# A two-block sequence model on one core: order of the gate stage, placement of two sums of squares, and form of a reduction

**Profile.** One profiled execution on the slowest core, in us unless ns is written; L12 is line 12 of the kernel. 1 busy time (PEld: TensorE's weight loads), 2 busy tenths in 40 slices (PEclk: granted clock), 3 DMA queues, 4 the chain that ended last, 5 costly groups with the idle time before them and its releaser, 6 DMA issues.

```text
span 1368.2 us, 22288 instructions
## 1 busy us (share of the span) xinstructions
PE 1293.6 (95%) x9198; PEld 1184.9 (87%) x9198; DVE 817.2 (60%) x1199; ACT 640.2 (47%) x953; POOL 113.3 (8%) x101
## 2 busy tenths in 40 slices
PE   6989999999999999789999999988899998999997
PEld 6968888888899889689999989987789998999996
DVE  5784554444786746676655677657644566644444
ACT  6354544343566535443444456544145454544443
POOL 0220000000001212140001000104210000000000
PEclk9998999999999999899999999999999999999999
DMA  9535677777565252244444454452004554455540
GB/s 313 186 123 177 217 254 258 265 270 246 186 203 165 65 180 93 94 150 133 159 143 139 160 164 124 124 154 93 1 1 156 184 184 155 157 186 188 187 145 31
DMA packets 164571, 219.46 MB, mean 160 GB/s; under 512 B 5401, under 2 KB 135287, under 8 KB 164343
## 3 DMA queue, kind: packets, MB, share of 16 engines
q1 hardware_dynamic: 162610, 215.88, 48.5%
q10 hardware_dynamic: 1860, 2.16, 0.5%
HBM read 216.19 MB, written 1.05 MB: 159 GB/s over the span
## 4 chain that ended last, share of the span: by engine, by line
PE 76%; DVE 9%; issue 6%; ACT 4%; DVEq 2%; DMA 2%; ACTq 1%; POOL 1%; POOLq 1%; SPq 0%
PE bank L535 21%; PE bank L537 20%; PE bank L536 20%; DVE w_lo L526 2%; PE bank L820 2%; PE bank L598 2%; PE bank L808 1%; PE bank L1313 1%; PE bank L1291 1%; ACT w_hi L517 1%; PE bank L1298 1%; DVEq L2168 1%; DMA arena<-in_vec_rows 1%; PE bank L828 1%; DVE arena L2208 1%
## 5 line engine op out<-in xcount | busy, mean ns | idle before, releaser
L526 DVE TENSOR_TENSOR w_lo<-w_raw,w_hi 128x1024 fp32r<-128x1024 f32 (+1 forms) x350 | 423.7, 1251 | 191.3 <-ACT w_hi L517 185.5
L535 PE MATMUL bank<-act_hi,w_hi 128*128 128x256 f32 x1744 | 504.3, 289 | 18.9 <-DVE act_lo L2132 6.5
L536 PE MATMUL bank<-act_lo,w_hi 128*128 128x256 f32 x1744 | 497.8, 285 | 0.0
L537 PE MATMUL bank<-act_hi,w_lo 128*128 128x256 f32 x1744 | 497.5, 285 | 0.0
L517 ACT ACTIVATE w_hi<-w_raw 128x1024 fp32r<-128x1024 f32 (+1 forms) x350 | 348.7, 1040 | 109.7 <-PE bank L537 87.4
L535 PEld LDWEIGHTS bank<-act_hi,w_hi 128*128 128x128 f32 x1744 | 339.0, 194 | 34.0 <-issue 21.3
L536 PEld LDWEIGHTS bank<-act_lo,w_hi 128*128 128x128 f32 x1744 | 339.2, 194 | 0.9 <-issue 0.5
L537 PEld LDWEIGHTS bank<-act_hi,w_lo 128*128 128x128 f32 x1744 | 338.9, 194 | 0.0
L535 PE MATMUL bank<-w_hi,side_hi 128*128 128x512 f32 (+1 forms) x392 | 153.0, 390 | 0.5 <-DVE w_lo L526 0.5
L537 PE MATMUL bank<-w_hi,side_lo 128*128 128x512 f32 (+1 forms) x392 | 149.6, 382 | 0.0
L536 PE MATMUL bank<-w_lo,side_hi 128*128 128x512 f32 (+1 forms) x392 | 149.6, 382 | 0.0
(11 more groups left out here) (323 smaller groups left out, 1505.6 us busy)
## 6 DMA issues: line engine op xcount, KB each, us to landing
w_raw<-in_w_in SPq DMA_DIRECT2D x40, 1024.0 KB, 5.8
w_raw<-in_w_up SPq DMA_DIRECT2D x32, 1024.0 KB, 5.5
w_raw<-in_w_down SPq DMA_DIRECT2D x32, 1024.0 KB, 5.0
w_raw<-in_w_mod SPq DMA_DIRECT2D x24, 1024.0 KB, 5.2
w_raw<-in_w_ffn_in SPq DMA_DIRECT2D x22, 1024.0 KB, 5.1
w_raw<-in_w_gate SPq DMA_DIRECT2D x20, 1024.0 KB, 5.1
w_raw<-in_w_ffn_out SPq DMA_DIRECT2D x11, 1024.0 KB, 4.9
w_raw<-in_w_out SPq DMA_DIRECT2D x8, 1024.0 KB, 7.4
```

What stands on the lines that cost most here:

```text
L526: nc.vector.tensor_tensor(wlo[:, slot, 0:n], raw[:, st.slot(name), n * half:n * (half + 1)], whi[:, slot, 0:n].bitcast(F32), ALU.subtract) ...
L535: nc.tensor.matmul(o, ahi, bhi, start=start, stop=False, skip_group_check=True)
L536: nc.tensor.matmul(o, ahi, blo, start=False, stop=False, skip_group_check=True)
L537: return nc.tensor.matmul(o, alo, bhi, start=False, stop=stop, skip_group_check=True)
```

**Timings so far.**

- Median of 3 runs: 1373.5 us (1370.04 to 1374.02)
- The profiled execution's own time: 1370.04 us
- Its span: 1368.2 us
- TensorE (PE) busy: 1293.6 us (95%)
- VectorE (DVE) busy: 817.2 us (60%)
- ScalarE (ACT) busy: 640.2 us (47%)
- GpSimd (POOL) busy: 113.3 us (8%)
- Chain that ended last: PE, DVE, ACT: 76%, 9%, 4%

**Reference program.**

```python
def rmsnorm(x, g):
    xf = x.astype(jnp.float32)
    y = xf * lax.rsqrt(jnp.mean(xf * xf, axis=-1, keepdims=True) + EPS)
    return (y * g.astype(jnp.float32)).astype(x.dtype)

def modulate(t, gain, shift, scale):
    return rmsnorm_2(t, gain) * (1 + scale) + shift

# first_block, each of 2 layers ends with (x: 256 tokens x 1024):
#   hn = rmsnorm(h, norm3[i])
#   gate = sigmoid(hn @ w_gate[i])
#   h = h + gate * (p[i] @ w_ple[i])
# after the last layer: x = rmsnorm(h, final_norm)
# second_block begins with: h = modulate(x, norm1_g, shift, scale); projections of h
```

**Change tried.**

- The sums of squares of both layers (three in each): one reduction over a view with the tile index innermost replaces three additions.
- Gate stage: the matmul of norm 3's sum goes behind gate column 1 instead of column 0. The splits of chunks 49 to 52 move in the lists of VectorE and ScalarE: 49 goes ahead of the sum of squares, 50 ahead of the root, 51 behind `gated(0)`, and 52 behind `gate_in(3)` and ahead of `gated(3)`. The steps of the next layer's input move too.
- Behind the last layer: the weighted squares for the second block's first norm go to a tensor of their own (`pre_x`), made by GpSimd for tiles 0 to 5 and by VectorE for tiles 6 and 7, and are summed with ones. The plain squares for the final norm are made by one ScalarE instruction once all of `h` is done, and are summed after the weighted ones.

```diff
                     for i in range(2):
                         turn_rows(pe, (layer, f"h3{2 * c + i}"), 2 * c + i, down_rows, 2 * c + i)
                 for c in range(4):
-                    if c == 1:
+                    if c == 2:
                         ssq("ssq3", 3, banks.claim(pe, (layer, "ssq3"), 3))
                     b = banks.claim(pe, (layer, f"gate{c}"), c)
                     project(pe, (layer, 48 + c), lambda m: (b, T * m), KT, all_hi, all_lo,
...
                     mm = nc.tensor.matmul(ps[b][:, 0:T], ones, src[:, k, :], start=k == 0, stop=k == KT - 1)
                 full(mm, b)
-            sums = C("norm1"), C("final")
-            for tiles_of in (range(6), range(6, KT)):
-                for b in sums:
-                    for k in tiles_of:
-                        pe.wait_ge(S("sq_tiles"), k // 2 + 1)
-                        weight = final_g[:, 1, k:k + 1].broadcast_to([P, P]) if b == sums[0] else ones
-                        mm = nc.tensor.matmul(ps[b][:, 0:T], weight, h_sq[:, k, :], start=k == 0, stop=k == KT - 1)
-                    if k == KT - 1:
-                        full(mm, b)
+            b = C("norm1")
+            for k in range(KT):
+                if k % 2 == 0:
+                    if k < 6:
+                        pe.wait_ge(S("post_sq"), k // 2 + 1)
+                    else:
+                        pe.wait_ge(S("post_sq_end"), 1)
+                mm = nc.tensor.matmul(ps[b][:, 0:T], ones, pre_x[:, k, :], start=k == 0, stop=k == KT - 1)
+            full(mm, b)
+            sum_tiles(C("final"), h_sq, "sq_tiles", 0, KT)
             n_tiles = len(lat_tiles)
             left = [0]
...
                 project(pe, ("post", l), lambda m: (b, T * m), KT, all_hi, all_lo,
                         (lambda f: pe.wait_ge(S("merged_act"), f + 1)) if c == 0 else None)
                 l += 1
-            sum_tiles(C("norm2"), pre_x, "sq_tiles", 4, 2)
+            sum_tiles(C("norm2"), pre_x, "sq_tiles", 1, 2)
             nff = FF2 // 256
             def ffn_out(j, l):
...
                 pe.wait_ge(S("ffo_dve"), c + 1)
                 for i in range(2):
                     turn_rows(pe, f"h5{2 * c + i}", 2 * c + i, ffo_rows, 2 * c + i)
-            sum_tiles(banks.claim(pe, "final2", 4), pre_x, "sq_tiles", 8, 2)
+            sum_tiles(banks.claim(pe, "final2", 4), pre_x, "sq_tiles", 5, 2)
             for half in range(2):
                 for t in range(TT):
                     c = 2 * half + t
...
                     if c == 1:
                         split_hi(act, chunk(layer, 49))
                 square_tiles()
-
+                split_hi(act, chunk(layer, 50))
                 def next_input(c):
                     if layer + 1 < DEPTH:
-                        if c == 2:
-                            done(51)
                         norm_hi("n1", LV, lambda k: wait("h1_ready", k // 2 + 1, 4) if k % 2 == 0 else None,
                                 range(2 * c, 2 * c + 2), in_hi)
-                    else:
-                        wait("h1_ready", c + 1, 4)
-                        two = slice(2 * c, 2 * c + 2)
-                        nc.scalar.activation(h_sq[:, two, :], h[:, two, :], ACT.Square).then_inc(S("sq_tiles"), 1)
                 b = W("ssq3")
                 rms(b, T, 1.0 / D, rstd[:, :]).then_inc(S("rstd_3"), 1)
-                split_hi(act, chunk(layer, 50))
                 for c in range(4):
+                    if c == 3:
+                        split_hi(act, chunk(layer, 52))
                     wait("gate_in", c + 1, 4)
                     nc.scalar.activation(update[c], update[c], ACT.Sigmoid).then_inc(S("gate_out"), 1)
-                    if c == 3:
-                        ln_exp_tables()
-                    next_input(c)
-                    if c < 2:
-                        split_hi(act, chunk(layer, 51 + c))
+                    if c == 0:
+                        split_hi(act, chunk(layer, 51))
+                    elif c < 3:
+                        next_input(c - 1)
+                ln_exp_tables()
+                done(51)
+                next_input(2)
+                next_input(3)
             W = full
             bank = banks.bank
             done = lambda l: act.wait_ge(pieces_done, st.pieces(("post", l), 1))
             nxt = lambda l: split_hi(act, ("post", l + 1)) if ("post", l + 1) in st.split else None
+            act.wait_ge(S("h1_ready"), 4 * DEPTH)
+            nc.scalar.activation(h_sq, h[:, :, :], ACT.Square).then_inc(S("sq_tiles"), 1)
             rms(W("norm1"), T, 1.0 / D, rstd[:, :], bias=col("eps2")).then_inc(S("post_rstd"), 1)
             for k in range(KT):
                 act.wait_ge(S("mt"), k + 1)
...
                 def sum_squares(n):
                     wait("sq_ready", n, 3)
-                    v.tensor_tensor(sq[:, 0:4, :], sq[:, 0:4, :], sq[:, 4:8, :], ALU.add)
-                    dve.drain()
-                    v.tensor_tensor(sq[:, 0:2, :], sq[:, 0:2, :], sq[:, 2:4, :], ALU.add)
-                    dve.drain()
-                    v.tensor_tensor(red, sq[:, 0, :], sq[:, 1, :], ALU.add).then_inc(S("ssq_in"), 1)
+                    v.tensor_reduce(red, sq.rearrange("p k t -> p t k"), AX.X, ALU.add).then_inc(S("ssq_in"), 1)
                 split_lo(dve, chunk(layer, 1))
                 sum_squares(1)
...
                         split_lo(dve, chunk(layer, 48))
                         norm_lo("n3", 2 * KT, range(0, 2))
                 norm_lo("n3", 2 * KT, range(2, 8))
+                split_lo(dve, chunk(layer, 49))
                 sum_squares(3)
-                split_lo(dve, chunk(layer, 49))
+                split_lo(dve, chunk(layer, 50))
                 wait("rstd_3", 1, 1)
                 def gate_in(c):
...
                     if layer + 1 < DEPTH:
                         norm_lo("n1", LV, range(2 * c, 2 * c + 2), in_hi, in_lo, KT)
-                for c in range(3):
-                    gate_in(c)
-                    split_lo(dve, chunk(layer, 50 + c))
-                    gated(c)
-                    if c < 2:
-                        next_input(c)
+                gate_in(0)
+                gate_in(1)
+                gated(0)
+                split_lo(dve, chunk(layer, 51))
+                gated(1)
+                gate_in(2)
+                next_input(0)
+                gated(2)
+                next_input(1)
                 gate_in(3)
+                split_lo(dve, chunk(layer, 52))
+                gated(3)
                 next_input(2)
-                gated(3)
                 next_input(3)
...
             done = lambda l: dve.wait_ge(pieces_done, st.pieces(("post", l), 1))
             nxt = lambda l: split_lo(dve, ("post", l + 1)) if ("post", l + 1) in st.split else None
+            for k in range(6, 8):
+                v.scalar_tensor_tensor(pre_x[:, k, :], h[:, k, :], final_g[:, 1, k:k + 1], h[:, k, :], ALU.mult, ALU.mult)
+            dve.drain().then_inc(S("post_sq_end"), 1)
             dve.wait_ge(S("post_rstd"), 1)
             modulated(h, lambda k: final_g[:, 0, k:k + 1], lambda k: modc[:, k, 0:1], ("mt", "mt_hi"), "mt_act")
...
                 if layer == CTX_LAYER:
                     pool_delta(pool, "ctx", D_CTX)
+            for c in range(3):
+                pool.wait_ge(S("h1_ready"), 4 * (DEPTH - 1) + c + 1)
+                for k in range(2 * c, 2 * c + 2):
+                    g.tensor_scalar(pre_x[:, k, :], h[:, k, :], final_g[:, 1, k:k + 1], None, ALU.mult)
+                pool.drain()
+                g.tensor_tensor(pre_x[:, 2 * c:2 * c + 2, :], pre_x[:, 2 * c:2 * c + 2, :], h[:, 2 * c:2 * c + 2, :],
+                                ALU.mult).then_inc(S("post_sq"), 1)
             pool_delta(pool, "lat", D_LAT)
```

**Outcome.** The kernel now needs 0.59% more time.

| | before | after | ratio, 95% interval |
|---|---|---|---|
| First measurement, 6 runs each | 1373.12 us | 1381.53 us | 1.0059 [1.0038, 1.0081] |
| Again, on another chip, 11 and 6 runs | 1370.76 us | 1381.3 us | 1.0080 [1.0068, 1.0093] |

The change makes the kernel slower, by 8.4 us in the first measurement and 10.5 us in the second, under 1%; about 2 us were forecast.

A forecast was written before the change was run, and what follows sets the result against it. TensorE was taken as nearly always busy, with two stops that end on VectorE. Plus 1.3 us (layer 0), plus 0.5 (layer 1) and nothing for the reduction made about plus 2 on 1373.5: 1375.5 us, range 1371.5 to 1379.

The forecast's parts named there:

- its sentence on the slower side: Both layers: chunk 51's split holds gate 3 by 1 to 2 us and GpSimd's products come late: 1379.5 us; slower 0.18.
- plus 0.5 us: End of layer 1: last h at about 820.1 us, whole square ends near 822.0 and holds the root: plus 0.5.
- the whole square on ScalarE as what holds the root: End of layer 1: the square, three times 0.63 us or a little more, ends near 822.0; not holding, about 1372 us.
- The forecast plus 1.3 us: End of layer 0: chunk 52's split behind the last gate_in brings the last low parts at about 396.1, not 394.8.
- "nothing": Sums of squares: the one-pass reduction replaces three additions that end ahead of what waits for them, so no time changes.
- the 0.3 us that the forecast gave the later sum for norm 3: Front of gate 1: the later ssq3 saves about 0.3 us per layer, already counted in the layer ends.

**Why the prediction was wrong.**

The forecast was 1375.5 us, 2 us above the 1373.5 known then, within 1371.5 to 1379; it came to 1381.5. The main cause of the slowdown is that GpSimd's products come late in the new gate order: at the end of layer 1 the first sum waits for them, TensorE stands idle for 4.62 us and then runs its last tiles at half clock, so that the root starts 11.37 us behind the last `gate_in` instead of 6.04. The stretch around it, from VectorE's split of layer 1's chunk 48 to that of the second block's chunk 4, grew from 60.0 to 66.2 us, 6.2 of the 13.3 us by which the two profiled executions differ; in a repeat, against the same profile of the kernel before, it grew by 4.8 of 10.7. Taking the products away, with the gate order and the reduction left as changed, shortened that stretch from 64.8 to 59.9 us and the kernel by 3.15 us, from 1381.3 to 1378.15 beside each other on one chip. So this is the largest part and not the whole: without the products the kernel was still 7.4 us slower than before. And with both sums made as before, in the new gate order and with the reduction, the root came 3.4 us sooner behind the last `gate_in`, but the kernel was 0.86% slower than before, no better than the whole change with 0.59 and 0.80.

1. **The products on GpSimd, the step that failed most.** The sum of the forecast gave them no time; they appeared only in its sentence on the slower side, together with a late last gate, at 1379.5. For the end of layer 1 it counted plus 0.5 us; measured was plus 5.33. It took the whole square on ScalarE as what holds the root. The square did end late, at 829.78, but GpSimd's third pair ended at 829.88, and the sum still had four tiles to run. With the square alone as the limit the root would have started at least 7.40 us behind the last `gate_in` (822.38 to 829.78), 1.4 us more than before, an estimate from these rows; the other 4 us or so are the late products and the half clock. GpSimd's scaling of one tile takes 0.92 us when VectorE leaves it alone, and its product of a pair 1.27, so a forecast from these figures would have had the third pair ready near 825.3 us (an estimate), in time. Where the scaling starts beside VectorE's split it takes 2.9 to 3.1 us; and the split that started at 823.21, while GpSimd's product of 822.87 to 824.13 was running, took 3.14 us instead of 2.36. The Trainium skill, page "SBUF — State Buffer", section "SBUF: two separate sides", says that VectorE and GpSimd share one pair of ports that is locked for a whole instruction, also by a VectorE operation with two SBUF inputs against a GpSimd operation that reads SBUF. This trace agrees: the split at 814.97 keeps its 2.36 us, and the scaling that starts at 814.98 ends at 818.04, 0.7 us behind the split.

2. **Why that hits here.** The new gate order puts splits right behind the additions to `h` that start GpSimd's pairs: chunk 51's behind the first, chunk 52's beside the third. The first pair took 4.47 us for its two scalings, the second waited for it, and the third could start only at 824.11, 2.2 us after its `h` was done at 821.90, and then ran beside chunk 52's split. The later sum for norm 3 leaves less time as well: the first `gate_in` waited for its root until 811.43, and GpSimd started 7.4 us ahead of the last `gate_in` (814.98 and 822.38), in the old order 11.5 us (807.29 and 818.79). In the old order the first two pairs were slowed too, to 3.89 and 3.94 us for two scalings, but the third was not (1.81 us). With the old gate order and the same products TensorE waited 1.6 us for GpSimd, and the kernel was 0.37% slower than before (0.21 to 0.53%) instead of 0.59 or 0.80. The two parts cost more together than each alone: last `gate_in` to root took 6.04 us before, 6.72 with products and reduction in the old order, 8.01 with the new order, the reduction and the old sums, 11.37 with all.

3. **The end of layer 0: mechanism right, size too small.** The split of chunk 52 behind the last `gate_in` does stop TensorE; it idled 2.68 us. The forecast plus 1.3 us was the delay of VectorE's last parts, and there it holds: they ended at 396.07 us, forecast was 396.1. The whole stretch, from the split of layer 0's chunk 48 to that of layer 1's chunk 4, grew by 2.5 us, in the repeat by 2.7. Behind the stop the granted clock was 0.57 from 391 to 395 us, where before it was 1.00 in the same stretch; the forecast had no term for that. With three additions in the new order the stop was the same, 2.67 us, but the granted clock stayed at 1.00 from 391 to 400 us, and the stretch grew by 1.6. That fits the clock as the reason for the difference; as the reduction differs too, it is not shown.

4. **The reduction: "nothing" was wrong.** One instruction instead of three looked shorter, but it took 3.88 us against 2.51. Alone in the old kernel it made it 0.55% slower (0.34 to 0.77%). It held a split in layer 0's feed-forward, for which TensorE then waited 0.56 us, and lengthened TensorE's wait for GpSimd in layer 1 from 4.0 to 5.4 us. In the old gate order with the new sums TensorE also waited 0.8 us for the reduction itself at the end of each layer, and 0.5 us for the split behind it, where 0.2 were waited before; so the claim that it ends ahead of what waits for it did not hold. Its share inside the whole change stays open: with three additions back the first two waits were gone or as before, but the kernel was 0.83% slower than before, not better than the whole change. By the Trainium skill, "VectorE: DVE Perf Modes", section "The perf-mode tier table", a reduction runs in the plainest mode only; with the clock of 0.96 GHz on that page, 2048 elements are 2.1 us, an estimate that the 3.88 us exceed, so the measurement decides. The view steps 1 KB from element to element, a step that the additions do not have; a reduction over neighbouring elements was not run, so the reason is not shown.

5. **What held.** TensorE's gap of 0.17 us ahead of gate 1 closed, a gain near the 0.3 us that the forecast gave the later sum for norm 3; and the last gate waited only 0.22 us for chunk 51's split, so that half of the forecast's condition for a slower kernel did not come.

What stays open is how much of the rest is due to the clock, and why the parts do not add up. On one chip the mean granted clock was 0.971 with the whole change against 0.975 before. One stretch at half clock can be placed: in the first profile of the whole change the granted clock from 790 to 810 us was 0.91, in the repeat 1.00, and the end of layer 1 took 66.2 us in the one and 64.8 in the other, with the same idle times. Further stretches at half clock fell in different places of different kernels, away from the changed code; which of them the change causes was not separated. They may also hide part of a gain: the 4.9 us won at the end of layer 1 without the products came out as 3.15 us in the total.

**What to carry to other kernels.**

Before work goes to an engine that looks free (GpSimd was busy 8%), see what VectorE does at that very time: VectorE and GpSimd can hold each other up on SBUF, and the time of an operation alone is then the wrong figure. When a helper is replaced at several places, look at what waits behind each of them, and price one strided instruction from a row, not from the number of instructions. A split of weights that moves behind a step waiting for TensorE becomes TensorE's own stop, and a stop can cost more than its idle time when the clock is lower behind it.

**What the runs showed of the hardware.**

- GpSimd's scaling of a 128x256 tile took 0.92 us alone and 2.9 to 3.1 us beside a VectorE subtraction with both inputs in SBUF; the subtraction, two instructions, took 3.14 us instead of 2.36 where it started while a GpSimd product was running.
- VectorE's reduction of 128x2048 to 128x256 with a step of 1 KB took 3.88 us; three additions of 1024, 512 and 256 elements per partition over the same data took 2.51 us with what lies between them.
- Behind stops of 2.68 and 4.62 us TensorE ran with a granted clock of 0.57 and 0.52 (means over stretches of 4.0 and 6.8 us), near its level of 1.2 GHz; at the first place it had stood at 1.00 up to the stop. Behind a stop of 2.67 us at the same place, in the kernel with three additions, it stayed at 1.00, its level of 2.4 GHz.
